# Odd output projection split in two halves of its contraction, the first interleaved with the last retention head

**Profiler page.** How to read it: one execution, slowest core, us unless ns; L and a number is a source line. 1 busy time by engine, 2 the same in 40 slices (tenths; PEclk the granted TensorE clock), 3 DMA queues, 4 the chain that set the end, 5 groups by cost and what they waited for, 6 DMA issues and landing times.

```text
span 3168.7 us, 70413 instructions
## 1 busy us (share of the span) xinstructions
PE 2880.0 (91%) x22723; PEld 2687.5 (85%) x22723; DVE 2161.4 (68%) x5865; ACT 1500.1 (47%) x2828; POOL 144.8 (5%) x277
## 2 busy tenths in 40 slices
PE   7888883677789999999999999999699999999997
PEld 7788872334489999999999988898599999999997
DVE  4799978766666777756756665666466677757656
ACT  4333322333256765544545444554356755545544
POOL 0111101222100000000000000000000000000000
PEclk9899986666799999999999999999799999999999
DMA  6598854676655555555555656655455565655654
GB/s 218 205 323 310 310 206 144 224 244 236 230 174 171 178 184 183 181 180 181 182 181 171 203 200 212 219 192 198 149 179 172 179 185 180 184 179 180 190 168 138
DMA packets 181550, 627.56 MB, mean 198 GB/s; under 512 B 19536, under 2 KB 40416, under 8 KB 177104
## 3 DMA queue, kind: packets, MB, share of 16 engines
q1 hardware_dynamic: 135056, 449.74, 44.5%
q0 software_dynamic: 37920, 138.97, 12.9%
q10 hardware_dynamic: 8480, 37.59, 3.3%
HBM read 597.50 MB, written 28.73 MB: 198 GB/s over the span
## 4 chain that ended last, share of the span: by engine, by line
PE 73%; DVE 16%; issue 4%; DMA 3%; ACT 2%; DVEq 1%; ACTq 0%; POOLq 0%; POOL 0%; SPq 0%
PE stream L465 22%; PE stream L466 21%; PE stream L467 21%; DVE kring L1261 5%; DVE wlo L1138 4%; DMA vring<-in_cache_v 2%; PE stream L532 1%; PE mix L564 1%; PE mix L592 1%; DVE Sb L1261 1%; PE mix L674 1%; DVE ze L1179 1%; DMA raw<-in_w_even_in 1%; ACT whi L812 0%; PE mix L681 0%
## 5 line engine op out<-in xcount | busy, mean ns | idle before, releaser
L1138 DVE TENSOR_TENSOR wlo<-raw,whi 128x512 fp32r<-128x512 f32 (+1 forms) x1696 | 1099.6, 680 | 550.0 <-ACT whi L812 538.4
L812 ACT ACTIVATE whi<-raw 128x512 fp32r<-128x512 f32 (+1 forms) x1696 | 1014.6, 620 | 952.3 <-PE stream L467 825.3
L465 PE MATMUL stream<-hA_hi,whi 128*128 128x264 f32 x2688 | 787.9, 293 | 77.1 <-DVE ze L1179 40.0
L465 PE MATMUL stream<-hB_hi,whi 128*128 128x264 f32 x2816 | 800.9, 284 | 3.8 <-DVE ab L1199 3.8
L466 PE MATMUL stream<-hB_lo,whi 128*128 128x264 f32 x2816 | 799.2, 284 | 0.0
L467 PE MATMUL stream<-hB_hi,wlo 128*128 128x264 f32 x2816 | 798.7, 284 | 0.0
L466 PE MATMUL stream<-hA_lo,whi 128*128 128x264 f32 x2688 | 775.0, 288 | 0.0
L467 PE MATMUL stream<-hA_hi,wlo 128*128 128x264 f32 x2688 | 773.8, 288 | 0.0
L465 PEld LDWEIGHTS stream<-hA_hi,whi 128*128 128x128 f32 x2688 | 519.5, 193 | 104.6 <-DVE wlo L1138 58.9
L465 PEld LDWEIGHTS stream<-hB_hi,whi 128*128 128x128 f32 x2816 | 531.7, 189 | 4.3 <-DVE wlo L1138 4.2
L466 PEld LDWEIGHTS stream<-hB_lo,whi 128*128 128x128 f32 x2816 | 532.1, 189 | 0.1
(11 more groups left out here) (320 smaller groups left out, 2715.5 us busy)
## 6 DMA issues: line engine op xcount, KB each, us to landing
raw<-in_w_f_in SPq DMA_DIRECT2D x352, 512.0 KB, 3.7
kring<-in_cache_k POOLq DMA_DIRECT2D x128, 512.0 KB, 5.2
vring<-in_cache_v POOLq DMA_DIRECT2D x128, 512.0 KB, 5.0
raw<-in_w_f_o SPq DMA_DIRECT2D x128, 512.0 KB, 3.6
raw<-in_w_odd_in SPq DMA_DIRECT2D x128, 512.0 KB, 3.8
raw<-in_w_even_in SPq DMA_DIRECT2D x112, 512.0 KB, 6.0
raw<-in_w_f_o SPq DMA_DIRECT2D x64, 384.0 KB, 3.5
raw<-in_w_even_out SPq DMA_DIRECT2D x32, 512.0 KB, 4.1
```

The lines of the kernel that those rows point to most:

```text
L465: mm(bank, hi, p.src[0][:, kt, :], start=first, stop=False)
L812: A(whi[:, 4 * j + k, 0:n], raw[:, 4 * j + k, 0:n], ACT.Copy).then_inc(hi_done, 1)
L1138: v.tensor_tensor(wlo[:, 4 * j + k, 0:n], raw[:, 4 * j + k, 0:n], whi[:, 4 * j + k, 0:n].bitcast(F32), ALU.subtract).then_inc(lo_done, 1)
```

**Timings so far.**

- measured time, median of 3 runs: 3168.53 us (3167.55 to 3171.75)
- span of the profiled execution: 3168.7 us
- PE busy: 2880.0 us (91%)
- DVE busy: 2161.4 us (68%)
- ACT busy: 1500.1 us (47%)
- chain that ended last: PE 73%, DVE 16%, issue 4%, DMA 3%, ACT 2%
- HBM: 198 GB/s over the span

**Task.**

```python
def odd_mix(h, pos, w_in, w_out, gn, s0):
    z = h @ w_in                                   # 2048 x 8192
    q, k, v, g = jnp.split(z, ...)                 # 8 heads x 256 each
    ...                                            # rope of q and k
    o, S = retention_scan(heads(q), heads(k) * (DK_C ** -0.5), heads(v), s0)
    o = head_layer_norm(o, gn.reshape(H_C, 1, DV_C))
    o = moveaxis(o, 1, 2).reshape(B, T, H_C * DV_C) * jax.nn.silu(g)
    return o @ w_out, S                            # 2048 x 2048

# in run_trunk, for layer l
y, S = odd_mix(h, ...)
x = x + y
h = rms_norm(x, norm_ffn[l])
y, buf = conv_ffn(h, ...)
x = x + y
```

**Change tried.** The output projection becomes two phases over the same weights. `O_HALF` takes the first 8 of the 16 contraction tiles (heads 0 to 3) of all 16 output tiles; two of its tiles, of 24 matmuls each, stand ahead of each of the 8 stages of the last retention head. VectorE adds each to `x`. `O_OUT` then takes the other 8 contraction tiles (heads 4 to 7), adds again and does the norm. The matmuls and the bytes of weights stay the same; there are 16 more evacuations. In the part for `O_OUT`, ScalarE splits four units and then does the norm of two tiles; VectorE does two units, one tile, two units, one tile.

```diff
-        O_OUT = add("out_norm_hB", w_odd_out, 0, MT, 4, mixed)
+        O_HALF = add("out", w_odd_out, 0, MT, 4, mixed, half=0)
+        O_OUT = add("out_norm_hB", w_odd_out, 0, MT, 4, mixed, half=1)
...
+            def stream_half(p, i, k):
+
+                pe.wait_ge(tile_free, 4 * i + (p.t0 + k - 1))
+                for n in range(2):
+                    slot = 2 * k + n
+                    pe.wait_ge(lo_done, 8 * i + (p.u0 + slot + 1))
+                    for q in range(4):
+                        kt, c = 8 * p.half + 4 * n + q, slice(q * P, (q + 1) * P)
+                        hi, lo = whi[:, slot, c], wlo[:, slot, c]
+                        start, stop = n == 0 and q == 0, n == 1 and q == 3
+                        mm(st[k % 2][:, 0:TOK], hi, p.src[0][:, kt, :], start=start, stop=False)
+                        mm(st[k % 2][:, 0:TOK], hi, p.src[1][:, kt, :], start=False, stop=False)
+                        ins = mm(st[k % 2][:, 0:TOK], lo, p.src[0][:, kt, :], start=False, stop=stop)
+                    ins.then_inc(unit_used, 1)
...
+            pe.wait_ge(QV.sem, QV.before(HEADS // 2))
+            pe.wait_ge(QA.sem, QA.before(HEADS // 2))
             for s in range(ZH):
+                for k in (2 * s, 2 * s + 1):
+                    stream_half(O_HALF, k // 4, k % 4)
                 retention_stage(HEADS - 1, 1, s)
             pe.wait_ge(QV.sem, QV.before(HEADS))
             pe.wait_ge(QA.sem, QA.before(HEADS))
-            stream(O_OUT, 0, MT // 2)
+            with pe.Fori(0, MT // 4) as i:
+                for k in range(4):
+                    stream_half(O_OUT, i, k)
...
+            def body_halves(p, nxt):                      # ScalarE
+
+                def four(i, ahead, n):
+                    for j in range(2):
+                        hi_tile(ahead, n, j)
+                        evac(p, 2 * i + j, 0)
+                        evac(p, 2 * i + j, 1)
+                with act.Fori(0, MT // 4 - 1) as i:
+                    four(i, p, i + 1)
+                four(MT // 4 - 1, nxt, 0)
...
             for s in range(ZH):
+                if s < ZH - 2:
+                    hi_tile(O_HALF, s // 2 + 1, s % 2)
+                else:
+                    hi_tile(O_OUT, 0, s % 2)
                 retention_stage(HEADS - 1, 1, s, more=False)
...
+            def two_halves(p, i, j, ahead, n):            # VectorE
+
+                for e in range(2):
+                    lo_tile(ahead, n, j, range(2 * e, 2 * e + 2))
+                    evac(p, 2 * i + j, e)
+
+            def body_halves(p, nxt):
+                with dve.Fori(0, MT // 4 - 1) as i:
+                    for j in range(2):
+                        two_halves(p, i, j, p, i + 1)
+                for j in range(2):
+                    two_halves(p, MT // 4 - 1, j, nxt, 0)
...
+            start_phase(O_HALF)
             for s in range(ZH):
+                if s < ZH - 2:
+                    two_halves(O_HALF, s // 2, s % 2, O_HALF, s // 2 + 1)
+                else:
+                    two_halves(O_HALF, s // 2, s % 2, O_OUT, 0)
                 retention_stage(HEADS - 1, 1, s)
```

More of the change, by code:

```diff
@@ L110, with __init__, units_end @@
 class Phase:
-    def __init__(self, kind, weights, first, tiles, ktu, src, t0):
+    def __init__(self, kind, weights, first, tiles, ktu, src, t0, u0, half):
         self.kind, self.w, self.first, self.n, self.ktu, self.src, self.t0 = kind, weights, first, tiles, ktu, src, t0
-        self.u0 = 4 * t0
+        self.u0, self.half, self.upt = u0, half, 4 if half is None else 2
     def end(self):
         return self.t0 + self.n
+    def units_end(self):
+        return self.u0 + self.upt * self.n
 def hybrid_step(nc, x_in, vecs, conv_state, w_even_in, w_even_out, w_odd_in, w_odd_out, w_f0_in, w_f0_o0, w_f0_o1,
@@ L281, in hybrid_step, with add @@
         phases = []
-        def add(kind, w, first, tiles, ktu, src):
-            phases.append(Phase(kind, w, first, tiles, ktu, src, phases[-1].end() if phases else 0))
+        def add(kind, w, first, tiles, ktu, src, half=None):
+            t0, u0 = (phases[-1].end(), phases[-1].units_end()) if phases else (0, 0)
+            phases.append(Phase(kind, w, first, tiles, ktu, src, t0, u0, half))
             return phases[-1]
@@ L420, in load_pair @@
                     n = p.ktu * P
-                    row = i * 2 + (p.first + half // 2)
+                    row = i * 2 + (p.first + half // 2) if p.half is None else i * 4 + (p.first + half)
                     if not (isinstance(i, int) and p is phases[0] and i == 0):
@@ L424, in load_pair @@
                         sp.wait_ge(lo_done, i * 8 + (p.u0 + 2 * half + 2 - SLOTS))
-                    src = p.w[bass.ds(row, 1), half % 2, :, :].rearrange("o p (s n) -> p (o s) n", s=2)
+                    src = p.w[bass.ds(row, 1), half % 2 if p.half is None else p.half, :, :].rearrange("o p (s n) -> p (o s) n", s=2)
                     sp.dma_start(raw[:, 2 * half:2 * half + 2, 0:n], src).then_inc(raw_landed[half], 16)
@@ L434, in _ @@
                     hgrn_states()
-                with sp.Fori(1 if peeled else 0, p.n // 2) as i:
+                with sp.Fori(1 if peeled else 0, p.upt * p.n // 8) as i:
                     load_pair(p, i)
@@ L1096, in project @@
                 if isinstance(h, int) and h == HEADS - 1 and s >= ZH - 2:
-                    hi_tile(O_OUT, 0, s % 2)
+                    hi_tile(O_HALF, 0, s % 2)
                 else:
@@ L1115, in _ @@
             act.wait_ge(r_sf_stored, 16 * HEADS)
-            body(O_OUT)
-            turn_over(O_OUT, F1[0])
+            body_halves(O_OUT, F1[0])
             rough_root(3)
@@ L1131, in _, with lo_tile @@
                 steps.start(dve)
-            def lo_tile(p, i, j):
-                for k in range(4):
+            def lo_tile(p, i, j, part=range(4)):
+                for k in part:
                     dve.wait_ge(hi_done, 8 * i + (p.u0 + 4 * j + k + 1))
@@ L1175, in evac @@
                 if not p.kind.startswith("ffn") or j == 0:
-                    dve.wait_ge(unit_used, 4 * t + (p.u0 + 4))
+                    dve.wait_ge(unit_used, p.upt * t + (p.u0 + p.upt))
                 bank = st[j]
@@ L1635, in project @@
                 if isinstance(h, int) and h == HEADS - 1 and s >= ZH - 2:
-                    lo_tile(O_OUT, 0, s % 2)
+                    lo_tile(O_HALF, 0, s % 2)
                 else:
@@ L1640, in project @@
                 v.tensor_tensor(zo[:, ZH * par + s, :], st[s % 2][:, 0:TOK], rstd[:, :], ALU.mult).then_inc(tile_free, 1)
-            dve.wait_ge(unit_used, 4 * F0[-1].end())
+            dve.wait_ge(unit_used, F0[-1].units_end())
             v.memset(rkv[:, :], 0.0).then_inc(ret_cleared, 1)
@@ L1723, in _ @@
             pool.wait_ge(FV.sem, FV.before(FT))
-            pool.wait_ge(unit_used, 4 * F0[-1].end())
+            pool.wait_ge(unit_used, F0[-1].units_end())
             for dst, src in ((ropec[:, :, :], c_rope_c), (sdec[:, :, :], c_sdec), (gam[:, :], c_gamma), (eye4[:, :], c_eye4), (pairs[:, :], c_pairs),
```

**Effect.** Change in run time: -0.45%.

The changed kernel took 3153.4 us (median of 6 runs, 3149.7 to 3159.7) against 3168.4 us (6 runs, 3167.6 to 3171.8): ratio 0.9955, 95% interval 0.9942 to 0.9968, so 15.0 us less.

A forecast was written before the change was run, and what follows sets the result against it. Bounds: the last head's serial chain (40.5 us), then TensorE alone on the projection (94 us). Last norm near 2367 instead of about 2384 gives -17 us, clock about 1 us more: 3151 us, 3142 to 3160 in 8 of 10 cases.

The forecast's parts named there:

- Last head under a stream: Last retention head: chain grows from 40.5 us towards 63.3 us; second half starts near 2307, some 21 us later.
- The fear that the added work stands in line ahead of every stage: Last head: nothing overlaps, head takes 86 us, second half 60, kernel about 3180 us; slower in any way 0.03.
- VectorE would pace the second half: Second half of output projection: VectorE needs about 7.0 us per two tiles, against 5.7 us of matmuls; whole about 60.
- the wait for ScalarE's square and scaled copy: Norm in second half: VectorE waits twice per two tiles for square and copy, 0.42 us each, 1.7 in all.
- Eight pairs: Second half: its tiles taken two at a time, about 7.0 us each two, 56 us in all.
- the lead-in: Second half: fill, which with the last norm brings 56 us to about 60.
- TensorE would start the second half nearer full clock: Start of second half: TensorE's higher clock gives back about 1 us more.
- the sum: Last head through last norm: norm done near 2367 instead of about 2384, so -17 us.

The follow-up runs named there:

- the second batch: Changed kernel, unaltered, run again: 3151.4 us against 3165.1 us for the kernel before, ratio 0.9961.
- the second pair: Second traces of the kernel before and the changed kernel, both unaltered: spans 3165.7 and 3149.8 us; medians of those runs 3164.9 and 3151.4 us.

**Why the prediction of 3151 us was right in time and where two of its steps failed.**

The prediction was 17 us less, with a range of 3142 to 3160 us: the last head grows by 21 us under its new stream, VectorE then paces the second half, and TensorE's clock gives back 1 us more. 3153.4 us was measured. Only 10.3 us of the measured difference lie at the change's place; the rest of the agreement is luck, as the last points show.

**The main cause of the gain: half of the output projection's matmuls run while the last retention head's serial chain goes on.** With both halves streamed but the first one behind the last head, the kernel took 3171.2 us against 3165.1 for the kernel before and 3151.4 for the changed one. The stretch from the result of head 6 (the second last of the heads 0 to 7) to the next layer's first matmul was 145.1 us; interleaved it was 125.9 us, and in the kernel before 136.3 us. So interleaving is worth 19.2 us, splitting without it costs 8.8 us, and 10.4 us remain.

**Last head under a stream: right.** It was said that the last head would grow from 40.5 us towards the 63.3 us of a head with a full stream beside it, and that the second half would start 21 us later. Head 7's result came 61.3 us after head 6's, and the second half's first matmul 20.7 us later than before. The fear that the added work stands in line ahead of every stage (a last head of 86 us and a kernel of about 3180; its own terms give 3176) did not come true: over these 62 us TensorE was busy 55.7 us at clock 0.98, against 21.0 of 41 us at 0.59 before. The Trainium skill's page "Perfetto Trace Analysis", section "Optimization Strategy", says that kernels whose busiest engine changes with the regime may gain by interleaving the regimes; the trace agrees, 384 matmuls that take 46 us at full pace being taken in for 20.7 us.

**VectorE would pace the second half: right; by how much: wrong.** The prediction put two tiles at 7.0 us and the whole, from the first matmul to the last norm, at 60 us. Measured: 3.81 us per tile (7.6 for two) and 67 us (2297.4 to 2364.4). The term that was mis-sized is the wait for ScalarE's square and scaled copy, taken as 0.84 us per tile, where VectorE stood idle 1.2 us or more in 13 of the 16 tiles. The 0.42 us was the length of another ScalarE copy; the scaled copy of the norm takes 0.50 us, and the rest of the 0.4 us that is missing lies between the end of an instruction on one engine and the start of the next on the other. Eight pairs at 7.6 us are 5 of the 7 us by which the whole was too short. The Trainium skill's page "ScalarE: Activation LUTs", section "What ACT_TABLE_LOAD costs", states that a per-partition operand adds about 93 ns to an ACTIVATE; the trace agrees in size, with 0.41 to 0.43 us for the square and 0.50 us for the copy that takes its scale from a column of `vec`. The other 2 us are the lead-in: the first tile's difference (`hB_lo`) started 9.2 us after the first matmul. TensorE began at half clock (15 matmuls at 0.22 us), and ScalarE did the splits of two tiles first; with the norm put behind two splits instead of four it was 7.7 us.

**TensorE would start the second half nearer full clock, for about 1 us: wrong.** TensorE stood 5.4 us for head 7's result, and then 15 matmuls took 0.22 us each, where 17 did before: 0.2 us.

**That the norm is the pace, and neither transfers nor ScalarE's order, was tested.** With the norm steps taken out from between the tiles the same 384 matmuls ran in 48.2 us instead of 61.0, gapless (the kernel as a whole took 3178.5 us, as the norms then ran alone behind them). With ScalarE's order changed to two splits, one norm, the pace stayed at 3.81 us per tile and only 2.4 us of the stretch were won, mostly at the first tile. What sets the pace is VectorE's line, its wait for ScalarE included: two splits 1.20 us, addition and wait 1.66, difference 0.60, sum 0.35. The Trainium skill's page "Perfetto Trace Analysis", section "Optimization Strategy", says that consistent bubbles can mean too few buffers for the next tile; here TensorE has such a bubble, mostly 0.60 to 0.71 us per tile, ended by VectorE's addition that frees a bank, but with the same two banks and no norm between, it vanished.

**A pause that had not been forecast.** Before, TensorE went from the output projection to the next layer's first tile without a gap (2380.83 to 2380.95). Now it stands 2.57 us for the norm of tile 14, and part of the next layer's first tile then runs at half clock, 0.22 us per matmul instead of 0.12. But before, a stretch at half clock came one step later (granted clock 0.66 from 2395 to 2400 us), and from that first matmul to the end both kernels take the same, 787.8 and 787.9 us.

**What the sum would have been without luck.** The change's own stretch gave 10.3 us where 17 were forecast; two traces of each kernel have 924.0 and 924.1 us against 913.7 and 913.6 us behind head 6's result. 3168.4 - 10.3 = 3158 us would still have been inside the range, near its upper end. The medians differ by 15.0 and, in the second batch, 13.7 us. The remaining 3 to 5 us lie ahead of the change. In the traces that part goes apart in the heads of layer 0's recurrence (HGRN). Engines by window there, 560 to 880 us (busy us of PE, PEld, DVE, ACT, POOL, clock, DMA share, GB/s), before and after:

```profile
560.00:880.00 320.00, 234.10 (x1736) 123.63 (x1736) 220.48 (x450) 102.97 (x209) 64.35 (x122) 0.68 0.67 226
```

```profile
560.00:880.00 320.00, 228.46 (x1800) 128.28 (x1801) 227.64 (x461) 108.59 (x219) 64.79 (x122) 0.73 0.70 235
```

After, more work is done in the same 320 us at a higher granted clock, 0.73 against 0.68. In the second pair the clocks were 0.70 before and 0.73 after. Head 6's result came at 2244.7 and 2241.6 us in the two traces of before, and at 2235.1, 2236.2, 2235.6 and 2237.2 in the four of kernels with the interleaved half; but the kernel with the halves not interleaved had 2242.6 at a clock of 0.71, though its code ahead of the odd layer is the same. Unchanged, the kernel before spread over 12.5 us in 16 runs.

A trace is one run of many, and an estimate from the medians sorts the kernels otherwise. A median time, less the 1.6 to 1.7 us by which every time exceeds its span, less the traced stretch behind head 6's result (0.1 us apart or less in the two traces of either kernel, and taken to be as steady in the others), puts that result at 2239 to 2243 us in four sets of runs of the kernel before, at 2238 and 2236 in two of the changed one, at 2237 with the halves not interleaved (its trace is the slowest of ten runs), at 2236 with ScalarE's order changed, and at 2242 with the norm behind the second half (its trace is the fastest of five). So kernels with the same code ahead of the odd layer differ by some 6 us, as much as the changed one and the one before, and the 3 to 5 us can't be counted as a gain of the change. Whether a program's placement in memory or only chance decides how long TensorE keeps its clock there was not tested and stays open.

**What to carry to other kernels.**

A contraction can be cut so that its first half, whose inputs are ready, runs beside the serial tail that makes the second half's. Price the tail by a steady round of the same mix: a head with a full stream beside it had taken 63.3 us, and the last head then took 61.3. Halving a tile halves the matmuls but not the per-tile work of the other engines, so write down each engine's line per half tile, with the waits in it, before counting on TensorE's pace. And when two traces are compared, first find how much of the difference lies ahead of the change.

**What the runs showed of the hardware that was not expected.**

In a stretch where TensorE's small matmuls alternate with waits, the granted clock differed between executions of different programs with the same code there (0.68 to 0.75 over 560 to 880 us), and the stretch's end moved from 853.6 to 862.9 us. The norm of one tile, alone and in strict turn between VectorE and ScalarE, took 2.25 us from one tile to the next, although its four instructions are 0.42 to 0.50 us each, 1.84 us together: about 0.4 us of each turn is covered by none of them.
